# A depthwise convolution computed two output phases at a time on TensorE, inside an eight-core decoder block

## What was changed

A column group now holds 16 channels x 2 output phases (even and odd samples), and its 128 input rows hold 16 channels x 2 phases x 4 lags, that is 8 samples. A matmul covers 256 columns (pairs of samples) and each chunk of 128 channels takes 2 halves x 4 steps x 4 column groups. The gated channels are written to DRAM split by phase, and read back in pieces of 268 elements instead of 540. The sums of squares are computed on GpSimd from the copied sums instead of on ScalarE; two more additions on VectorE join the two halves; the matrix of the statistics has 1/512 in every second row of a column, and its products have 256 columns. SiLU writes to `zp`, whose rows are phase-mixed, and eight SBUF-to-SBUF transfers bring them into `zT`. From the second block on, gate 3 is computed ahead of branch 0 and each later gate one step earlier; the products for the second half's modulation move from the end of a block to the next one. Bank pairs follow the new order. The tables built on the host change to match; they are left out here, as are the new names for the waits.

```diff
-    taps = at("taps", o_r, [P, 16, 540], BF16)
-    yb = at("yb", o_y, [P, 4, T])
+    taps = at("taps", o_r, [P, 32, 268], BF16)
+    zp = at("zp", o_r, [P, 8, HB], BF16)
+    yb = at("yb", o_y, [P, 8, HB])
...
-    gate_pair = (C, E, B, A, C, A, C, A)
-    branch_pair = (C, E, B, E, B, E, B, C)
+    gate_pair = (C, E, B, C, B, C, B, C)
+    branch_pair = (E, A, E, A, E, A, B, E)
...
-                x0 = it * T + PAD - 28 - j
-                e.dma_start(out=taps[32 * j:32 * j + 32, 4 * c:4 * c + 4, 0:540],
-                            in_=glu_d[c * P:(c + 1) * P, x0:x0 + 540].rearrange("(g p) t -> p g t", g=4)).then_inc(
+                x0 = it * HB + PAD - 12 - j
+                e.dma_start(out=taps[32 * j:32 * j + 32, 8 * c:8 * c + 8, :],
+                            in_=glu_d[2 * c * P:(2 * c + 2) * P, x0:x0 + 268].rearrange("(g p) t -> p g t", g=8)).then_inc(
                     q_tap[c].sem, 16)
+
+        def unmix(it):
+
+            for u in range(2):
+                e.wait_ge(*a_z.at(it, 4 * u + 3))
+                for h in range(2):
+                    for w in range(2):
+                        e.dma_start(out=zT[64 * h:64 * h + 64, 2 * u:2 * u + 2, w * HB:(w + 1) * HB],
+                                    in_=zp[w::2, 4 * u + h:4 * u + 4:2, :]).then_inc(q_z[u].sem, 16)
...
-                e.wait_ge(*t_g.at(0, 3))
+                unmix(0)
...
+                unmix(it)
...
-            for q in range(8):
-                for g in range(4):
-                    mm = e.matmul(ps[32 * g:32 * g + 32, b, :], lhsT=wt[:, q * 16 + 4 * c + g, :],
-                                  rhs=taps[:, 4 * c + g, 28 - 4 * q:28 - 4 * q + T], start=(q == 0), stop=(q == 7),
-                                  tile_position=(0, 32 * g))
+            for h in range(2):
+                for q in range(4):
+                    for g in range(4):
+                        k = 8 * c + 4 * h + g
+                        mm = e.matmul(ps[32 * g:32 * g + 32, b, h * HB:(h + 1) * HB], lhsT=wt[:, 32 * q + k, :],
+                                      rhs=taps[:, k, 12 - 4 * q:12 - 4 * q + HB], start=(q == 0), stop=(q == 3),
+                                      tile_position=(0, 32 * g))
             mm.then_inc(t_conv.sem, 1)
             free[b] = a_conv.at(it, 2 * c + 1)
 
         def stats(it):
             for b in C:
                 e.wait_ge(*free[b])
-            e.matmul(ps[:, bank_mean, :], lhsT=ones_f[:, :], rhs=nrm[0], start=True, stop=True)._wait_ge(*v_sum.at(it, 4))
-            e.matmul(ps[:, bank_sq, :], lhsT=ones_f[:, :], rhs=nrm[2], start=True, stop=True)._wait_ge(
-                *v_sum.at(it, 5)).then_inc(t_stat.sem, 1)
+            if it == 0:
+                e.wait_ge(*v_ones.at(0, 0))
+            e.matmul(ps[:, bank_mean, 0:HB], lhsT=ones_f[:, :], rhs=nrm[0][:, 0:HB], start=True, stop=True)._wait_ge(
+                *v_sum.at(it, 6))
+            e.matmul(ps[:, bank_sq, 0:HB], lhsT=ones_f[:, :], rhs=nrm[2][:, 0:HB], start=True, stop=True)._wait_ge(
+                *v_sum.at(it, 7)).then_inc(t_stat.sem, 1)
...
-                if j == 0:
-                    mm._wait_ge(*a_z.at(it, c))
+                if j == 0 and c % 2 == 0:
+                    mm._wait_ge(*q_z_all(it, c // 2))
...
+                if it > 1 and c == 1:
+                    mod_quad(it - 2)
...
+            if it > 0:
+                gate(it, 3)
             branches(it, 0)
             branches(it, 1)
-            gate(it, 3)
+            gate(it, 4 if it > 0 else 3)
             branches(it, 2)
-            gate(it, 4)
+            gate(it, 5 if it > 0 else 4)
             branches(it, 3)
-            gate(it, 5)
+            gate(it, 6 if it > 0 else 5)
             branches(it, 4)
-            gate(it, 6)
+            gate(it, 7 if it > 0 else 6)
             branches(it, 5)
-            gate(it, 7)
             if it == 0:
+                gate(0, 7)
                 transposes(1)
-            if 1 <= it <= 6:
-                mod_quad(it - 1)
...
-            bias = cols[:, C_BDWA + c:C_BDWA + c + 1]
-            e.activation(out=yb[:, c, :], in_=ps[:, b, :], func=AF.Identity, bias=bias, scale=1.0)._wait_ge(
-                *t_conv.at(it, c)).then_inc(a_conv.sem, 1)
-            if c == 0:
-                e.wait_ge(q_glu[0].sem, 16 * (it + 1))
-                e.wait_ge(q_glu[1].sem, 16 * (it + 1))
-            elif c == 1:
-                e.wait_ge(q_glu[2].sem, 16 * (it + 1))
-                e.wait_ge(q_glu[3].sem, 16 * (it + 1))
-            else:
-                e.wait_ge(*v_sum.at(it, 2 * c - 3))
-            e.activation(out=nrm[2 if c == 0 else 3], in_=ps[:, b, :], func=AF.Square, bias=bias, scale=1.0).then_inc(
-                a_conv.sem, 1)
+            for h in range(2):
+                k = 2 * c + h
+                e.activation(out=yb[:, k, :], in_=ps[:, b, h * HB:(h + 1) * HB], func=AF.Identity,
+                             bias=cols[:, C_BDWA + k:C_BDWA + k + 1], scale=1.0)._wait_ge(
+                    *t_conv.at(it, c)).then_inc(a_conv.sem, 1)
 
         def store_glu(it, c):
             e.wait_ge(*v_glu.at(it, c))
-            e.dma_start(out=glu_d[c * P:(c + 1) * P, PAD + it * T:PAD + (it + 1) * T], in_=glu[:, c, :]).then_inc(
+            e.dma_start(out=glu_d[2 * c * P:(2 * c + 2) * P, PAD + it * HB:PAD + (it + 1) * HB].rearrange(
+                "(p w) t -> p w t", w=2), in_=glu[:, c, :, :]).then_inc(
...
-            e.activation(out=nrm[0], in_=ps[:, bank_mean, :], func=AF.Square)._wait_ge(
+            e.activation(out=nrm[0][:, 0:HB], in_=ps[:, bank_mean, 0:HB], func=AF.Square)._wait_ge(
                 *t_stat.at(it, 0)).then_inc(a_ms.sem, 1)
-            e.activation(out=nrm[0], in_=nrm[0], func=AF.Ln, bias=eps_t[:, 0:1], scale=1.0)._wait_ge(
+            e.activation(out=nrm[0][:, 0:HB], in_=nrm[0][:, 0:HB], func=AF.Ln, bias=eps_t[:, 0:1], scale=1.0)._wait_ge(
                 *v_var.at(it, 0)).then_inc(a_ms.sem, 1)
-            e.activation(out=nrm[1], in_=nrm[0], func=AF.Exp, scale=-0.5)._wait_ge(
+            e.activation(out=nrm[1][:, 0:HB], in_=nrm[0][:, 0:HB], func=AF.Exp, scale=-0.5)._wait_ge(
                 *a_ms.at(it, 1)).then_inc(a_ms.sem, 1)
-            for c in range(4):
-                e.activation(out=zT[:, c, :], in_=yb[:, c, :], func=AF.Silu,
-                             scale=cols[:, C_LNAG + c:C_LNAG + c + 1], bias=cols[:, C_LNAB + c:C_LNAB + c + 1])._wait_ge(
-                    *v_z.at(it, 4 + c)).then_inc(a_z.sem, 1)
+            for k in range(8):
+                e.activation(out=zp[:, k, :], in_=yb[:, k, :], func=AF.Silu,
+                             scale=cols[:, C_LNAG + k:C_LNAG + k + 1], bias=cols[:, C_LNAB + k:C_LNAB + k + 1])._wait_ge(
+                    *v_z.at(it, 4 + k // 2)).then_inc(a_z.sem, 1)
...
-            e.tensor_tensor(out=glu[:, c, :], in0=ps[:, b, :], in1=sc[:, sig_slot[c], :], op=ALU.mult)._wait_ge(
-                *t_a1.at(it, 2 * c)).then_inc(v_glu.sem, 1)
...
-            e.tensor_tensor(out=sc[:, q, :], in0=ps[:, bc, :], in1=sc[:, q, :], op=ALU.mult)._wait_ge(
+            e.tensor_tensor(out=sc[:, q, :].rearrange("p (b w) -> p b w", w=2), in0=by_token(ps[:, bc, :]),
+                            in1=sc[:, q, :].rearrange("p (b w) -> p b w", w=2), op=ALU.mult)._wait_ge(
...
         def presum(it, c):
 
             e.wait_ge(*a_conv.at(it, 2 * c + 1))
+            here = yb[:, 2 * c:2 * c + 2, :].rearrange("p h b -> p (h b)")
             if c == 1:
-                e.tensor_tensor(out=nrm[0], in0=yb[:, 0, :], in1=yb[:, 1, :], op=ALU.add).then_inc(v_sum.sem, 1)
-                e.tensor_tensor(out=nrm[2], in0=nrm[2], in1=nrm[3], op=ALU.add).then_inc(v_sum.sem, 1)
+                e.tensor_tensor(out=nrm[0], in0=yb[:, 0:2, :].rearrange("p h b -> p (h b)"), in1=here,
+                                op=ALU.add).then_inc(v_sum.sem, 1)
+                e.tensor_tensor(out=nrm[2], in0=nrm[2], in1=nrm[3], op=ALU.add)._wait_ge(*p_sq.at(it, 1)).then_inc(
+                    v_sum.sem, 1)
             else:
-                e.tensor_tensor(out=nrm[0], in0=nrm[0], in1=yb[:, c, :], op=ALU.add)._wait_ge(
+                e.tensor_tensor(out=nrm[0], in0=nrm[0], in1=here, op=ALU.add)._wait_ge(
                     *v_sum.at(it, 2 * c - 4)).then_inc(v_sum.sem, 1)
+                e.wait_ge(*p_sq.at(it, c))
                 e.tensor_tensor(out=nrm[2], in0=nrm[2], in1=nrm[3], op=ALU.add)._wait_ge(
                     *v_sum.at(it, 2 * c - 3)).then_inc(v_sum.sem, 1)
+
+        def presum_halves(it):
+
+            for i in range(2):
+                acc = nrm[2 * i]
+                e.tensor_tensor(out=acc[:, 0:HB], in0=acc[:, 0:HB], in1=acc[:, HB:T], op=ALU.add)._wait_ge(
+                    *v_sum.at(it, 4 + i)).then_inc(v_sum.sem, 1)
...
+        def squares(it):
+
+            for c in range(4):
+                here = yb[:, 2 * c:2 * c + 2, :].rearrange("p h b -> p (h b)")
+                if c == 0:
+                    for k in range(4):
```

(97 more changed lines are left out.)

9 lines of the change are left out of this document (4 added, 5 removed).

## The program it belongs to

```
h = layer_norm(x) * (1.0 + sc1[:, None]) + sh1[:, None]
proj = h @ w_in[l]
a_val, a_gate, u_pool, gate_a, gate_b = jnp.split(proj, [COL_A_VAL, COL_A_GATE, COL_POOL, COL_GATE_A], axis=-1)
ya = a_val * jax.nn.sigmoid(a_gate)               # 512 channels
ya = causal_dwconv(ya, w_dw_a[l], b_dw_a[l])      # 31 taps, depthwise
ya = jax.nn.silu(layer_norm(ya, ln_a_g[l], ln_a_b[l]))
ya = ya @ w_pw_a[l]
pooled = causal_multiscale_pool(u_pool)
yb = jnp.einsum("bsgc,gcd->bsgd", pooled, w_pool[l]).reshape(bsz, s, D_MODEL) * pool_scale[l]
merged = jax.nn.sigmoid(gate_a) * ya + jax.nn.sigmoid(gate_b) * yb
mix = merged @ w_out[l]
x = layer_norm(ALPHA * x + g1[:, None] * mix, ln1_g[l], ln1_b[l])
# then a gated MLP of width 2816 with a causal depthwise convolution of 3 taps
```

## Where the time went without the edit

| what | before |
|---|---|
| time, median of 3 runs | 1667.87 us |
| the profiled execution (its span, slowest core) | 1666.5 us |
| TensorE busy | 1589.6 us (95%) |
| VectorE busy | 1223.7 us (73%) |
| ScalarE busy | 863.0 us (52%) |
| GpSimd busy | 535.5 us (32%) |
| mean granted TensorE clock, the slowest core | 0.992 of full |
| mixer, one block late in it (82 us from 528 us): TensorE, VectorE, ScalarE, GpSimd busy | 81.61, 61.42, 43.80, 26.99 us |
| first 118 us: TensorE busy | 79.16 us |
| waits of the convolution's matmuls for their inputs, whole span | 16.5 us in 5 waits |

### Profiler output for the unedited kernel

The page is one execution under the profiler, slowest core; times in us unless marked ns, Lnnn a source line. Parts: engine busy times, 40 slices in busy tenths (PEclk is TensorE's granted clock), DMA queues, the critical chain, the costliest instruction groups (busy, mean ns, idle before and its releaser), DMA issues.

```text
span 1666.5 us, 24427 instructions; the slowest of 8 cores (1648.9 to 1666.5 us)
## 1 busy us (share of the span) xinstructions
PE 1589.6 (95%) x8427; PEld 734.8 (44%) x8570; DVE 1223.7 (73%) x1758; ACT 863.0 (52%) x1587; POOL 535.5 (32%) x745
## 2 busy tenths in 40 slices
PE   2898899999999999999999999999999999999997
PEld 1343344444444444444344444444444444444443
DVE  2154786868686866688879698698597796986986
ACT  2365527272828282827638537356275374473550
POOL 1142232323333323425505315234044053251340
PEclk9999999999999999999999999999999999999999
DMA  9997575747575756979721222212222221222101
GB/s 171 162 192 196 146 151 122 181 110 178 121 174 127 173 123 165 208 207 194 209 80 69 61 89 89 64 70 73 73 76 77 89 77 51 76 89 64 64 1 63
DMA packets 102778, 196.06 MB, mean 118 GB/s; under 512 B 39600, under 2 KB 60336, under 8 KB 100784
## 3 DMA queue, kind: packets, MB, share of 16 engines
q1 hardware_dynamic: 90256, 151.77, 31.5%
q0 software_dynamic: 7792, 38.54, 14.5%
q10 hardware_dynamic: 4608, 4.20, 0.8%
HBM read 180.53 MB, written 56.13 MB: 142 GB/s over the span
## 4 chain that ended last, share of the span: by engine, by line
PE 74%; DVE 9%; DMA 9%; ACT 2%; SPq 2%; issue 2%; POOL 0%; ACTq 0%; DVEq 0%; POOLq 0%
PE ps L722 29%; PE ps L572 18%; PE ps L736 13%; PE ps L634 6%; PE ps L611 3%; PE ps L583 3%; DMA sb_taps<-glu 3%; DMA glu<-sb_glu 2%; DMA sb_ada_b<-wada 2%; DMA sb_xr<-x 1%; DVE sb_sc L1213 1%; SPq L437 1%; DMA sb_x<-x 1%; DVE sb_sc L1210 1%; SPq L317 1%
## 5 line engine op out<-in xcount | busy, mean ns | idle before, releaser
L722 PE MATMUL ps<-sb_hT,sb_wup 128*128 128x512 bf16 x2760 | 606.5, 379 | 3.2 <-DVE sb_xr L1022 0.3
L722 PEld LDWEIGHTS ps<-sb_hT,sb_wup 128*128 128x128 bf16 x2816 | 275.3, 98 | 333.1 <-DVE sb_xr L1022 0.7
L572 PE MATMUL ps<-sb_hT,sb_win 128*128 128x512 bf16 x1758 | 394.4, 379 | 7.7 <-DVE sb_g1b L1118 3.9
L736 PE MATMUL ps<-sb_wdn,sb_gT 128*128 128x512 bf16 x1380 | 305.4, 380 | 5.5 <-POOL sb_gT L1386 4.0
L572 PEld LDWEIGHTS ps<-sb_hT,sb_win 128*128 128x128 bf16 x1792 | 175.1, 98 | 218.5 <-DVE sb_g1b L1118 4.2
L1386 POOL TENSOR_TENSOR sb_gT<-sb_yg,sb_sc 128x512 bf16<-128x512 f32 x176 | 224.2, 1276 | 52.1 <-ACT sb_yg L945 50.5
L736 PEld LDWEIGHTS ps<-sb_wdn,sb_gT 128*128 128x128 bf16 x1408 | 138.3, 98 | 171.4 <-DVE sb_sc L1213 4.4
L959 ACT ACTIVATE sb_yg<-ps,sb_cols 128x512 f32<-128x512 f32 x176 | 137.7, 783 | 69.2 <-PE ps L722 69.1
L1375 POOL TENSOR_TENSOR sb_mg<-sb_sc 128x512 bf16<-128x512 f32 x64 | 105.6, 1651 | 176.1 <-DVE sb_sc L1063 176.0
L959 ACT ACTIVATE sb_sc<-ps,sb_cols 128x512 f32<-128x512 f32 x176 | 136.2, 774 | 41.6 <-PE ps L722 34.3
L1210 DVE SCALAR_TENSOR_TENSOR sb_sc<-ps,sb_cols,sb_sc 128x511 f32<-128x511 f32 x176 | 130.8, 743 | 24.8 <-ACT sb_stash L962 23.5
(11 more groups left out here) (115 smaller groups left out, 1573.2 us busy)
## 6 DMA issues: line engine op xcount, KB each, us to landing
sb_xr<-x SPq DMA_DIRECT2D x64, 512.0 KB, 6.6
sb_xs<-x SPq DMA_DIRECT2D x60, 512.0 KB, 4.0
sb_taps<-glu SPq DMA_DIRECT2D x128, 135.0 KB, 6.3
x<-sb_xr SPq DMA_DIRECT2D x32, 512.0 KB, 3.6
out<-sb_xs SPq DMA_DIRECT2D x31, 512.0 KB, 2.7
wsc<-wff POOLq DMA_DIRECT2D x21, 512.0 KB, 6.7
sb_win<-win POOLq DMA_DIRECT2D x14, 512.0 KB, 34.3
sb_wup<-wsc SPq DMA_DIRECT2D x14, 512.0 KB, 10.2
```

What stands on the lines that cost most here:

```text
L572: mm = e.matmul(ps[:, b, :], lhsT=win[:, k, kc, :], rhs=hT[it % 2][:, kc, :], start=(kc == 0), stop=(kc == KC - 1))
L722: mm = e.matmul(ps[:, b, :], lhsT=wup[n][:, w, kc, :], rhs=hT[0][:, kc, :], start=(kc == 0), stop=(kc == KC - 1))
L736: mm = e.matmul(ps[:, b, :], lhsT=gT[:, n, s * P:(s + 1) * P], rhs=wdn[:, n, h * 512:(h + 1) * 512], start=(n == 0), stop=(n == NFF - 1))
```

## On the chip

New time over old: 1.0552, so slower.

The changed kernel takes 1760.2 us (median of 5 runs) against 1666.1 us for the kernel before on the same chip: a ratio of 1.0552, 95% interval 1.0515 to 1.0589, so 5.5% slower, outside the forecast range. The ratio leaves out one run of each kernel in which the cores of one die ran at a lower clock. The profiled execution has a span of 1752 us.

A forecast was written before the change was run, and what follows sets the result against it. TensorE was taken to bound the mixer: about 4.1 us a block to win, cut by waits to 1.4 us, 10 us over seven blocks, with perhaps 2 us lost in the first; 1660 us, range 1642 to 1681 us.

The forecast's parts named there:

- The saving of the matmuls: Convolution and statistics on TensorE: 7.02 us down to 3.8 us and 0.86 us less, about 4.1 us a block.
- The wait for the sums: Statistics: sums by GpSimd and VectorE end at about 604.3 instead of 602.7 us; TensorE waits about 1.2 us.
- the time from SiLU's end to the rows' landing: Transfers between SiLU and the branches: taken as 4 us, leaving TensorE a wait of some 1.5 us.
- TensorE's arrival: At the branches, with gate 3 (3.6 us) ahead: about 619.5 us, SiLU ending at about 617 us.
- The first and the last block: First block waits about 4 us against 4.1 us of gain; the last counts among seven blocks gaining 1.4 us each.
- The later loads of block 1's rows: First block: its next rows load later, which costs perhaps 2 us.
- The way to the other side: Convolution's inputs, twice as many pieces: if each transfer takes 3 us longer, 1684 us; slower by over 2% had chance 0.06.

## Afterwards

### Why the prediction was wrong

The prediction was 1660 us, slightly faster than before, and gave a slowdown of over 2% a chance of 0.06. Measured were 1760.2 us. The main cause of the outcome is the round trip of the activated rows through DMA between SiLU and the branches. With the transfers taken out of the changed kernel it took 1681.5 us instead of 1760.2 us; with the transfers alone added to the kernel before, that kernel took 1763.7 us instead of 1668.4 us. TensorE waited 76.8 us for them in all, and ran at half clock (granted clock 0.50) behind each of these waits.

- **The saving of the matmuls was right.** The prediction took 7.02 us down to 3.8 us for the convolution and 0.86 us off the statistics. The convolution took 3.61 us, a little under the 3.8 us that the prediction had called the least, and the statistics 0.96 us (302.03 to 302.99 us), 0.76 us less. The saving is 4.2 us a block against 4.1 us forecast.
- **The wait for the sums was right in the late blocks and missed in the first.** GpSimd and VectorE take turns at the sums that the statistics read; the prediction put TensorE's wait for them at 1.2 us, and the trace shows 1.1 us. In block 0 it is 6.3 us, since the squares stand in GpSimd's order behind loads that wait for the convolution's inputs (14.2 us). With the squares back on ScalarE the kernel took 1739.2 us, so GpSimd's share in the loss is up to 21 us. That includes a shorter wait for the transfers, which then start sooner.
- **The step that failed is the time from SiLU's end to the rows' landing.** The prediction took 4 us, between the shortest (3.1 us) and the median (6.3 us) time of the convolution's transfers, and a wait of 1.5 us. Measured in block 2: SiLU ended at 315.28 us and the branches began at 324.08 us, 8.8 us later, with a wait of 7.1 us. The transfers start in the same moment as a 1 MB weight load of GpSimd: that load waits for VectorE's last product ahead of SiLU, the first transfers for SiLU's fourth output, and the two were issued 0.2 us apart. The one transfer issued ahead of the load landed in 2.1 us; the other seven landed at 322.4 to 324.4 us, around the load's own landing at 323.0 us. The branches were released by the fourth transfer, issued 0.06 us after SiLU's end and landed 8.3 us later. With the load held back the transfers landed in 2.1 us in the median over the span instead of 7.7 us, and the wait fell to 2.6 us, so the collision is the larger part, 4.5 of 7.1 us.
- **The queue of issues is the smaller part.** The eight transfers are issued one after another, 5.4 us from first to last, and the forecast had priced one transfer, not eight. The trace of before had shown such a queue for the convolution's inputs:

```profile
581.81 5.21 SPq L317 DMA_DIRECT2D sb_taps<-glu  x8
```

  Beside the load this queue was hidden, since all eight had been issued by 318.8 us. With the load held back it set the time: the branches had their last rows 4.9 us after SiLU's end (297.06 to 301.92 us), not far from the 4 us forecast.
- **TensorE came to the branches sooner than the forecast said.** It put SiLU's end at 617 us and TensorE's arrival at 619.5 us, 2.5 us later. Its own terms give 618.4 us (617.65 us before, less 3.2 and 0.86 us, plus the wait of 1.2 us and the gate of 3.6 us). Measured were 1.7 us between SiLU's end and the arrival, so of the 5.6 us by which the wait was missed 0.8 us come from here and 4.8 us from the landing.
- **The first and the last block were taken too lightly.** The forecast had about 4 us in block 0 and the usual 1.5 us in block 7. They waited 18.6 us and 15.1 us, because large weight loads are under way there: over the 19.6 us in which block 0's transfers were under way the DMA engines were busy throughout, at 194 GB/s. The load of modulation weights in block 0, 2 MB as written, was issued at 82.81 us and landed 40.1 us later, at 122.9 us; the transfers, issued from 104.0 us on, landed from 121.2 to 124.7 us. With the loads later, block 0 waited 7.3 us and block 7 3.7 us.

```profile
82.81 0.60 POOL L1322 DMA_DIRECT2D sb_ada_a<-wada  x1
...
sb_ada_a<-wada POOLq DMA_DIRECT2D x1, 2048.0 KB, 40.1
```

- **The price behind a wait was not in the sum.** TensorE's clock was granted at 0.50 for at least 4.2 us behind the 7.1 us wait of block 2, which cost 2.5 us there, and between 1.2 and 2.5 us in each of blocks 2 to 6. The larger figure exceeds the whole wait that was forecast. For block 2 the account closes to 0.7 us: 82.2 us, less 3.4 and 0.8 us saved, plus 7.1 us wait, 2.5 us slow clock, 1.1 us for the sums and 1.8 us for the modulation column give 90.5 us; 91.2 us were measured.
- **Of the side moves one was not priced and one priced too low.** The modulation products between the first projections, which the prediction left out, made TensorE wait 1.8 us in each of six blocks. The later loads of block 1's rows were put at 2 us; once the transfers no longer hid them, a wait of 10.2 us showed in block 0. With no transfers, the squares on ScalarE, those loads at their old place and the modulation products behind the pool projections the kernel took 1654.3 us, 0.7% faster than before (ratio 0.9933, interval 0.9903 to 0.9962). That kernel leaves out the reordering that the branches need, so it shows that the cheaper convolution is a gain and not that the whole change can be one.
- **The way to the other side that was named did not come.** As what could make the change slower, the prediction named the convolution's inputs, which now come in more and shorter pieces. They landed in 4.8 us in the median instead of 6.3 us, and the waits for them fell from 16.5 to 12.8 us.

### What to carry to other kernels

A layout change that makes matmuls cheaper may need its result moved back, and that move stands in the one chain that TensorE waits for. Price such a round trip as all its issues one after another plus a landing time under the traffic of that very moment, ask what other load is set off at or before the same time (here the small transfers behind a large load landed only when it did), and look at the first and the last block by themselves, where weights are loaded. Here each wait of 7 us also brought a stretch at half clock. And a small product moved to a new place is a new meeting point with the engine that reads its bank: 1.8 us at one place, 5.8 us at another, no wait of TensorE for it at a third.

### What the runs showed of the hardware

- The same transfer of 64 KB from SBUF to SBUF landed 2.1 us after its issue when the DMA engines were free, 6.7 us (median) beside a 1 MB load and 16.2 us (median) in block 0 beside the weight loads that stood there. The transfers issued behind the 1 MB load landed at 322.4 to 324.4 us, the load at 323.0 us; the one issued 0.18 us ahead of it took 2.1 us. Such a lead does not always help: in block 1 the first transfer was issued 0.17 us ahead of its load and took 9.9 us. One queue issued eight of them 0.65 to 0.7 us apart.
- A short wait need not cost clock, and the same wait may. With the loads held back, the waits of 0.53 and 2.03 us in block 2 were followed by matmuls at a granted clock of 1.00; in block 1 the waits were 0.54 and 2.02 us and the next branch took 1.71 us (217.10 to 218.81 us) instead of 0.86 us, at a granted clock of 0.50. After the waits of about 7 us in the changed kernel, in blocks 1 to 6, the clock of the first branch was 0.50 each time. The lines are block 2's:

```profile
299.28:302.40 3.12, 1.08 (x5) 0.36 (x6) 0.71 (x2) 1.97 (x4) 0.00 (x0) 1.00 0.23 68
302.40:306.00 3.60, 3.60 (x18) 1.63 (x17) 3.43 (x5) 0.65 (x1) 2.58 (x4) 1.00 0.27 39
```

- Matmuls of 256 columns in four column groups keep their rate: 128 of them took 3.61 us, 28 ns each, against 55 ns each at 512 columns.
